# Splitting weight blocks one block ahead, in place of two, in the attention stretches of a two-model fp32 kernel

## The chip, the cores and the metric

One Trainium2 chip, one core in use. The metric is the device time of one execution in microseconds (us); lower is better. The kernel before was run three times; the median counts.

## The reference, cut to what matters

Two small transformer models of two layers each run one after the other on 256 tokens of width 1024, in fp32. Each layer of the first model computes

```
h = x @ w_in                                  # dq dk dv sq sk sv iq ik iw ga gb
ya = rms_norm(diff_attention(dq, dk, dv))     # softmax minus lambda times softmax
yb = dsa_attention(sq, sk, sv, top 64 keys by the index scores of iq, ik, iw)
mix = (sigmoid(ga)*(ya @ w_bd) + sigmoid(gb)*(yb @ w_bs)) @ w_o
x = layer_norm(ALPHA*x + mix);  x = layer_norm(ALPHA*x + experts(x) + ple)
```

and each layer of the second model

```
p = rms_norm(x) @ w_in                        # mla, moba, retention inputs, three gates
mix = (sum over mla, moba, ret of sigmoid(g)*(o @ w_branch)) @ w_out
x = x + mix;  x = x + square(relu(rms_norm(x) @ w_up)) @ w_down
```

The attentions are short chains of scores, softmax, transposes of the probabilities, and the product with the values. The gate products (`ga`, `gb`, `g0`, `g1`, `g2`), `sv`, and the branch products have no part in a softmax and can be done while one runs.

## The kernel before

**Weight blocks.** All weights are laid out as one stream of blocks of at most 128 x 2048 fp32 numbers (1 MB), numbered in the order of their use; the number is `i`. Each block is fetched by SyncE's queue into a buffer: `ring0` to `ring2` in the stretches of interest. Except for the expert weights a block is then *split* into a high and a low part, so that three fast matmul passes give an fp32 product: ScalarE (ACT) casts it to `WSh` (L2190), VectorE (DVE) subtracts to get `WSl` (L1562), each in two halves of 1024 columns. There are three pairs of `WSh` and `WSl` (`PAIRS`), so the split of block i waits until TensorE (PE) has read block i-3. A buffer is free for its next fetch as soon as its split is done. The product of block i on PE waits for both halves of its `WSl` (`pe.wait_ge(lo_done, "block", i)`), and takes some 5.5 to 6 us.

**The order of work.** A planner (`Plan`) writes one list of steps: fetch, split, product, softmax and so on. Every engine walks that list from its head to its end and takes out its own part of each step, so that an engine's instructions are in the order of the list and none overtakes another. `take` marks the use of block i; it first calls `ahead`, which adds the splits of the blocks after it, and only then the caller adds the product of block i:

```
    def ahead(self, i, spec):
        ...
        ahead = [] if order is None else [j for j in range(i + 1, min(i + 4, len(order))) if not self.is_raw(order[j])][:min(2 + raw, self.limit)]
        for j in [i] + ahead:
            self.prepare(j, spec)
```

`raw` is true in the experts only, and a block that is split already is not split again. With `self.limit` at 3, its value in these stretches, every `take(i)` adds one split, that of block i+2.

**The attention stretches.** `attend` adds the steps of one attention: scores of the first 128 queries, `soft` (mask, maximum, exponential, scaling on DVE and ACT), scores of the second 128, the transposes `turn_p`, `weighted`. Between them `fill(n)` takes n products off the list `todo`. In layer 0 of the first model the list goes, from the first transposes on, with "split j" as before:

```
turn ST | split 16, gate 14 | turn DT, scores diff 0, soft diff 0, mix | split 17, gate 15
scores diff 1, turn_p, soft diff 1, mix, weighted diff 0 | split 18, sv 16 | split 19, sv 17
turn_p, scores dsa 0, weighted diff 1, soft dsa 0 | split 20, gate 18 | turn_split oa
split 21, gate 19 | scores dsa 1, turn_p, soft dsa 1, weighted dsa 0
split 22, branch 20 | split 23, branch 21 | turn_p | split 24, gate 22 | weighted dsa 1 | ...
```

Layer 1 has the same list. In the second model's layers the stretch begins with gate products 284 and 285 after the first mla scores; the moba attention has ret_gate 289 behind its first softmax, then

```
soft moba 0 | flat_split o0 | split 291, ret_gate 289 | split 292, branch 290
scores moba 1, turn_p, soft moba 1, weighted moba 0 | split 293, branch 291 | split 294, gate 292 | ...
turn_split o2, shifted_split o2 | split 302, gate 300 | split 303, gate 301 | split 304, branch 302
```

`lend` puts further buffers (`A0`, `A1`, `YA` ...) into the list of fetch buffers once the dsa attention of the first model is through.

Of the kernel before, what the change touches and what calls it, by code (L numbers as in the profile page):

```python
# [100 lines left out]
class Plan:  # L101
# [255 lines left out]
    def first_layer(self, l):  # L357
# [34 lines left out]
        self.pace = 0  # L392
        gates = self.gates("w_in", l, "ga", W1["ga"], src)
        self.todo.extend([*gates[:2], *self.wide("w_in", "sv", l, 0, W1["sv"], 512, src), *gates[2:]])
        self.turn("ST", l, 16, P)
        self.fill()
        self.no_more_than(0)
# [24 lines left out]
        fa = self.use("FA", "pe")  # L422
        self.turn_split("ob", l, 4, o=self.now("O"), fa=fa)
        self.fill(9)
        blocks = self.branch("w_branch_dsa", l, "ob", "gb", fa)
        blocks[0]()
        self.add("merged", l=l, stage=1, last="ob", h=0, fa=None)
# [144 lines left out]
    def second_layer(self, l):  # L572
# [59 lines left out]
        def ret_gate(j):  # L632
            i = self.take((w, (l,), 0, KD, W2["rg"] + 256 * j, W2["rg"] + 256 * (j + 1)))
            self.add("ret_gate", l=l, c=j, i=i, u=self.bank("dve"), src=src)
            self.release(i)
        self.todo.extend(self.gates(w, l, "g0", W2["g0"], src))
        self.todo.extend([lambda: ret_gate(0), lambda: ret_gate(1)])
        self.attend("mla", l, 8, (2, 1, 1))
        self.turn("MT", l, 16, P)
        self.fill(1)  # L640
# [25 lines left out]
        fa = self.use("FA", "pe")  # L666
        self.turn_split("o2", l, 4, o=o, fa=fa)
        self.fill(9)
        blocks = self.branch("w_branch_ret_2", l, "o2", "g2", fa)
        blocks[0]()  # L670
        self.add("merged", l=l, stage=2, last="o2", h=0, fa=None)
# [1903 lines left out]
```

## Time and profile before

| | |
|---|---|
| median of three runs | 1835.52 us (1835.51 to 1837.29) |
| the profiled execution, device time | 1833.96 us |
| its span in the profile | 1832.1 us |
| PE busy | 1785.3 us (97%) |
| DVE busy | 1131.1 us (62%) |
| ACT busy | 858.6 us (47%) |
| mean share of the 16 DMA engines, stretch 95 to 155 us | 0.35 |

The span is that of the profiled execution; the device time beside it has 1.9 us around the span. All rows below are of that one execution, in microseconds from the span's start. PE is nearly always busy, so the share alone says little; what counts is who makes PE wait, and in which stretch.

### The profile page before, as it was taken

How to read it: one execution, taken by the hardware profiler on the slowest of the kernel's cores; microseconds unless marked ns; L12 is line 12 of the kernel's file. 1: busy time of each engine (PE TensorE's matmuls, PEld its weight loads, DVE VectorE, ACT ScalarE, POOL GpSimd, SP SyncE). 2: the span in 40 equal slices, each digit the busy share in tenths (PEclk: the TensorE clock that was granted, in tenths of full speed). 3: DMA queues.
4: the chain of work that ended last, by engine and by line, in shares of the span. 5: the costliest groups of instructions: out<-in, count | busy, mean ns of one | idle time of the engine just before them, and what ended most of it. 6: DMA issues, size and time to landing. Idle time of an engine off the chain costs nothing.

```text
span 1832.1 us, 28760 instructions
## 1 busy us (share of the span) xinstructions
PE 1785.3 (97%) x11812; PEld 1447.6 (79%) x11812; DVE 1131.1 (62%) x2074; ACT 858.6 (47%) x1508; POOL 66.4 (4%) x76
## 2 busy tenths in 40 slices
PE   9999999999899999999989999999999999999998
PEld 8889875555688998555558899988888889988887
DVE  6986763332778768423247776775557577675555
ACT  5554532232445545223235564455554555345554
POOL 2000000000000000000000000000010000000001
PEclk9999999999999999999999999999999999999999
DMA  8437579999643575999985334455554533355552
GB/s 305 159 112 291 188 278 421 421 420 421 231 169 119 206 294 196 388 421 421 421 322 189 139 121 167 151 181 187 186 196 158 198 134 132 138 191 185 184 188 89
DMA packets 61050, 426.59 MB, mean 233 GB/s; under 512 B 6960, under 2 KB 7104, under 8 KB 11888
## 3 DMA queue, kind: packets, MB, share of 16 engines
q1 hardware_dynamic: 59760, 421.65, 60.7%
q8 instruction: 96, 1.57, 0.3%
q0 software_dynamic: 432, 1.82, 0.3%
q10 hardware_dynamic: 720, 1.19, 0.2%
q14 instruction: 42, 0.34, 0.1%
HBM read 423.59 MB, written 1.05 MB: 232 GB/s over the span
## 4 chain that ended last, share of the span: by engine, by line
PE 81%; DVE 14%; ACT 3%; issue 1%; POOL 1%; DMA 0%; DVEq 0%; POOLq 0%; ACTq 0%
PE bank L1163 63%; PE scp L1163 14%; DVE WSl L1562 5%; ACT SC L2248 1%; PE bank L1428 1%; DVE sm L1720 1%; DVE scp L1718 1%; POOL sm L2451 1%; ACT WSh L2190 1%; PE bank L1314 1%; PE bank L1287 1%; PE bank L1261 1%; DVE XB L1828 1%; DVE sm L1511 1%; DVE TMP L1705 0%
## 5 line engine op out<-in xcount | busy, mean ns | idle before, releaser
L1562 DVE TENSOR_TENSOR WSl<-ring,WSh 128x1024 fp32r<-128x1024 f32 (+4 forms) x404 | 462.8, 1188 | 151.7 <-ACT WSh L2190 151.2
L2190 ACT CAST WSh<-ring 128x1024 fp32r<-128x1024 f32 (+4 forms) x404 | 390.2, 1021 | 147.7 <-PE scp L1163 80.4
L1163 PE MATMUL bank<-XB,WSh 128*128 128x256 f32 (+1 forms) x1920 | 433.6, 315 | 3.0 <-DVE GT L1843 1.6
L1163 PE MATMUL bank<-XB,WSl 128*128 128x256 f32 x1216 | 331.7, 281 | 0.0
L1163 PEld LDWEIGHTS bank<-XB,WSh 128*128 128x128 f32 x1920 | 311.0, 191 | 22.9 <-DVE WSl L1562 2.7
L1163 PE MATMUL bank<-WSh,XB 128*128 128x512 f32 (+4 forms) x1088 | 311.8, 367 | 4.8 <-DVE WSl L1562 3.1
L1163 PEld LDWEIGHTS bank<-XB,WSl 128*128 128x128 f32 x1216 | 231.4, 190 | 6.5 <-DVE XB L1828 0.6
L1163 PEld LDWEIGHTS bank<-WSh,XB 128*128 128x128 f32 x1088 | 198.6, 188 | 35.0 <-DVE WSl L1562 4.0
L1163 PE MATMUL bank<-WSl,XB 128*128 128x512 f32 (+4 forms) x544 | 198.3, 365 | 0.0
L2060 DVE SCALAR_TENSOR_TENSOR TMP<-TMP,bank 128x128 f32<-128x128 f32 x64 | 18.4, 288 | 279.0 <-ACT TMP L2378 279.0
L1163 PE MATMUL scp<-WSh,FA 128*128 128x512 f32 x512 | 159.1, 389 | 0.0
L2382 ACT COPY WSF<-bank 128x256 f32<-128x256 f32 x64 | 23.8, 372 | 210.2 <-PE bank L1163 210.2
L1163 PE MATMUL bank<-FA,WSh 128*128 128x256 f32 x640 | 116.6, 284 | 0.7 <-DVE FA L1772 0.7
L1163 PEld LDWEIGHTS bank<-WSl,XB 128*128 128x128 f32 x544 | 102.5, 188 | 13.4
L1163 PEld LDWEIGHTS scp<-WSh,FA 128*128 128x128 f32 x512 | 96.1, 188 | 19.6
L1163 PEld LDWEIGHTS bank<-FA,WSh 128*128 128x128 f32 x640 | 99.6, 192 | 2.4 <-issue 2.4
L1163 PE MATMUL scp<-WSl,FA 128*128 128x512 f32 x256 | 99.6, 389 | 0.0
L1163 PE MATMUL bank<-WSh,FA 128*128 128x512 f32 (+1 forms) x336 | 94.8, 364 | 0.0
L1163 PE MATMUL bank<-FA,WSl 128*128 128x256 f32 x320 | 90.5, 283 | 0.0
L2248 ACT ACTIVATE SC<-scp,sm 128x256 f32<-128x256 f32 (+1 forms) x128 | 52.1, 419 | 62.5 <-DVE sm L1722 61.5
L1163 PE MATMUL bank<-A,WSF 128*64 128x256 f32 x640 | 74.2, 382 | 0.9 <-ACT WSF L2373 0.9
L1163 PEld LDWEIGHTS bank<-WSh,FA 128*128 128x128 f32 x336 | 60.7, 189 | 9.9
(315 smaller groups left out, 2436.0 us busy)
## 6 DMA issues: line engine op xcount, KB each, us to landing
ring<-wts SPq DMA_DIRECT2D x222, 1024.0 KB, 4.8
A<-wts SPq DMA_DIRECT2D x64, 1024.0 KB, 14.1
V<-wts SPq DMA_DIRECT2D x30, 1024.0 KB, 15.3
WSF<-wts SPq DMA_DIRECT2D x24, 1024.0 KB, 16.5
SC<-wts SPq DMA_DIRECT2D x16, 1024.0 KB, 16.0
PT<-wts SPq DMA_DIRECT2D x14, 1024.0 KB, 16.8
H<-wts SPq DMA_DIRECT2D x12, 1024.0 KB, 16.5
ring<-wts SPq DMA_DIRECT2D x8, 584.0 KB, 5.4
```

Of the source, the lines that this page charges most:

```text
L1163: return nc.tensor.matmul(dst, lhsT, rhs, start=start, stop=stop)
L1261: last = nc.tensor.transpose(bank[u % 4][0:s.w, j * P:(j + 1) * P], src, ident)
L1287: last = nc.tensor.transpose(bank[u % 4][:, j * P:(j + 1) * P], src(t, c), ident)
L1314: last = nc.tensor.transpose(bank[u % 4][:, (j - s.first) * P:(j - s.first + 1) * P], p_at(j // nk)[:, j % nk * P:(j % nk + 1) * P], ident)
L1428: last = nc.tensor.transpose(bank[u % 4][:, f * P:(f + 1) * P], SE[s.e % 2][:, f * P:(f + 1) * P], ident)
L1511: nc.vector.bn_stats(st[:, at:at + 6], src[:, g, c * chunk:(c + 1) * chunk]).then_inc(*dve_done.inc())
L1562: nc.vector.tensor_tensor(lo[:, c], buf[:, c], hi[:, c].bitcast(F32), ALU.subtract).then_inc(*lo_done.inc(("block", i)))
L1718: nc.vector.tensor_tensor(v, v, mask.unsqueeze(1).broadcast_to([P, 4, kl - m0]), ALU.add).then_inc(*dve_done.inc())
L2060: nc.vector.scalar_tensor_tensor(h, h, 1.0, v[:, :, 0, :], ALU.add, ALU.mult).then_inc(*dve_done.inc())
L2190: nc.scalar.copy(hi[:, c], buffers[s.buffer][:, c]).then_inc(*hi_done.inc(("half", i, k)))
L2248: ins = nc.scalar.activation(SC[:, h, 0:kl], scp[:, h, 0:kl], ACT.Exp, bias=nb[t][:, h:h + 1], scale=SCALE[s.name], accum_out=zs[t][:, h:h ...
L2382: nc.scalar.copy(SE[s.e % 2], bank[u % 4][:, 0:DE]).then_inc(*act_done.inc(("bank", u), ("SE", l, s.e)))
```

## The change

Four lines. At the start of the attention stretch of each layer of both models `self.limit` goes to 1, and goes back to 3 ahead of the last branch products. In between, `take(i)` adds the split of block i+1, in place of that of block i+2, ahead of the product of block i. The first `take` of a stretch adds none, since its i+1 is split already; the first one behind it adds two. Fetches stand in the list just ahead of their split and move with it. Nothing is computed otherwise.

```
@@ first_layer
         gates = self.gates("w_in", l, "ga", W1["ga"], src)
         self.todo.extend([*gates[:2], *self.wide("w_in", "sv", l, 0, W1["sv"], 512, src), *gates[2:]])
+        self.limit = 1
         self.turn("ST", l, 16, P)
...
         self.turn_split("ob", l, 4, o=self.now("O"), fa=fa)
         self.fill(9)
+        self.limit = 3
         blocks = self.branch("w_branch_dsa", l, "ob", "gb", fa)
@@ second_layer
         self.todo.extend([lambda: ret_gate(0), lambda: ret_gate(1)])
+        self.limit = 1
         self.attend("mla", l, 8, (2, 1, 1))
...
         self.turn_split("o2", l, 4, o=o, fa=fa)
         self.fill(9)
+        self.limit = 3
         blocks = self.branch("w_branch_ret_2", l, "o2", "g2", fa)
```

## Rows read from the trace of the kernel before

**Rows 1.** Attention stretches: length, busy PE, PEld, DVE, ACT, POOL, clock, DMA share.
```profile
95.00:155.00 60.00, 57.77 (x452) 52.44 (x449) 50.08 (x96) 35.97 (x96) 2.07 (x2) 1.00 0.35 121
565.00:632.00 67.00, 64.04 (x505) 58.74 (x504) 57.01 (x111) 38.23 (x99) 2.02 (x2) 1.00 0.35 126
1044.00:1168.00 124.00, 122.70 (x1061) 118.61 (x1062) 90.26 (x139) 61.05 (x128) 2.03 (x2) 1.00 0.35 128
1476.00:1600.00 124.00, 122.35 (x1060) 118.10 (x1058) 90.37 (x138) 61.07 (x127) 2.03 (x2) 1.00 0.36 128
```

**Rows 2.** Timeline of DVE, first model's layer 0: start us, us, instruction, [idle before].
```profile
115.49 0.69 DVE L1783 TENSOR_TENSOR O<-bank,sm 128x512 f32<-128x512 f32 x1 [1.23 <-POOL sm L2451]
116.10 4.62 DVE L1562 TENSOR_TENSOR WSl<-ring,WSh 128x1024 fp32r<-128x1024 f32 x4
120.64 0.88 DVE L1511 BATCH_NORM_STATS2 sm<-bank 128x6 f32<-128x128 f32 x4
...
129.93 2.36 DVE L1562 TENSOR_TENSOR WSl<-ring,WSh 128x1024 fp32r<-128x1024 f32 x2
...
136.04 0.68 DVE L1767 COPY PT<-bank 128x512 f32<-128x512 f32 x1
...
145.35 2.36 DVE L1562 TENSOR_TENSOR WSl<-ring,WSh 128x1024 fp32r<-128x1024 f32 x2
```

**Rows 3.** Timeline of PE, same stretch.
```profile
105.33 0.47 PE L1163 MATMUL bank<-WSh,XB 128*128 128x512 f32 x1
...
116.32 1.03 PE L1314 MATMUL bank<-CST,SC 128*128 128x128 f32 x8
...
118.38 2.05 PE L1163 MATMUL bank<-V,PT 128*128 128x128 f32 x16
...
126.81 0.48 PE L1163 MATMUL bank<-XB,WSh 128*128 128x256 f32 x2
...
133.80 1.09 PE L1314 MATMUL bank<-CST,SC 128*128 128x128 f32 x8
...
136.78 1.09 PE L1163 MATMUL bank<-PT,V 128*64 128x128 f32 x16 [0.82 <-DVE PT L1767]
137.81 0.50 PE L1163 MATMUL bank<-FA,WSh 128*128 128x256 f32 x2
...
149.42 1.04 PE L1314 MATMUL bank<-CST,SC 128*128 128x128 f32 x8
151.83 1.25 PE L1314 MATMUL bank<-CST,SC 128*128 128x128 f32 x8 [1.38 <-DVE H L1843]
```

**Rows 4.** Timeline of DVE, second model's layer 0.
```profile
1094.76 2.35 DVE L1562 TENSOR_TENSOR WSl<-ring,WSh 128x1024 fp32r<-128x1024 f32 x2
...
1110.73 2.36 DVE L1562 TENSOR_TENSOR WSl<-ring,WSh 128x1024 fp32r<-128x1024 f32 x2
...
1173.54 4.73 DVE L1562 TENSOR_TENSOR WSl<-ring,WSh 128x1024 fp32r<-128x1024 f32 x4 [0.26 <-ACT WSh L2190]
```

**Rows 5.** Timeline of PE, second model's layer 0.
```profile
1094.39 0.47 PE L1163 MATMUL bank<-FA,WSh 128*128 128x256 f32 x2 [0.33 <-DVE FA L1772]
...
1110.32 0.40 PE L1163 MATMUL bank<-XB,WSh 128*128 128x256 f32 x2
...
1173.73 0.40 PE L1163 MATMUL bank<-XB,WSh 128*128 128x256 f32 x2
```

**Rows 6.** Weight fetches: KB each, median us from issue to landing.
```profile
ring<-wts SPq DMA_DIRECT2D x222, 1024.0 KB, 4.8
```

**Rows 7.** Busy time and granted clock (PEclk) around a long idle stretch of PE.
```profile
476.00:481.00 5.00, 0.63 (x6) 0.20 (x2) 4.12 (x11) 0.06 (x1) 1.04 (x2) 0.97 0.39 126
...
482.00:488.00 6.00, 6.00 (x30) 6.00 (x31) 4.41 (x9) 5.12 (x10) 0.00 (x0) 0.54 0.02 5
```

**Rows 8.** Timeline of PE: sixteen transposes at either clock.
```profile
83.44 1.91 PE L1261 MATMUL bank<-CST,A 128*128 128x128 f32 x16
...
481.87 3.65 PE L1287 MATMUL bank<-CST,H 128*128 128x128 f32 x16 [5.24 <-ACT H L2341]
```

More of the change, by code:

```diff
@@ L394, in first_layer @@
         self.todo.extend([*gates[:2], *self.wide("w_in", "sv", l, 0, W1["sv"], 512, src), *gates[2:]])
+        self.limit = 1
         self.turn("ST", l, 16, P)
@@ L424, in first_layer @@
         self.fill(9)
+        self.limit = 3
         blocks = self.branch("w_branch_dsa", l, "ob", "gb", fa)
@@ L637, in second_layer @@
         self.todo.extend([lambda: ret_gate(0), lambda: ret_gate(1)])
+        self.limit = 1
         self.attend("mla", l, 8, (2, 1, 1))
@@ L668, in second_layer @@
         self.fill(9)
+        self.limit = 3
         blocks = self.branch("w_branch_ret_2", l, "o2", "g2", fa)
```

## The prediction

> **What bounds the kernel now.** I first read busy time by stretch. In the four attention stretches PE is busy 57.77 of 60, 64.04 of 67, 122.70 of 124 and 122.35 of 124 us [rows 1]. So PE waits there 2.2 + 3.0 + 1.3 + 1.6 = 8.1 us in all, and no new order of the same work can save more than this. DVE is busy 50.08 of the first 60 us, in a chain of short softmax steps that depend on PE and ACT. The reader is to see two queues that are both nearly full: PE stays fed only because products whose splits are ready fill the time of the softmax. The second view is the timeline of DVE, for when each `WSl` is ready [rows 2, 4]; the third, that of PE, for when each product starts [rows 3, 5].
>
> **How a moved split is timed.** From the change on, the split of block j stands where that of block j+1 stood: behind the same softmax instructions, ahead of the same product. Every engine keeps the list's order, so the new split j ends about when the old split j+1 ended. The old start of product j on PE is known too. Where the old end of split j+1 is earlier than the old start of product j, nothing is lost; where it is later, PE waits for the difference. So the question is which products directly follow the product before them on PE, while their new split stands behind a softmax on DVE. I went through all of them: twelve moved splits in each layer of the first model, eighteen in each of the second.
>
> **First model, layer 0, first loss.** `sv` is two blocks, 16 and 17, that follow each other on PE from 105.33 to 116.32 us [rows 3]; the second starts half way, at 110.9. Its split comes now in the place of block 18's. DVE reaches that place after the softmax and mix of the second 128 queries and the scaling of the first output (L1783, which starts at 115.49 after waiting 1.23 for POOL). Splits 18 and 19 ran there in one go, 4.62 us from 116.10, so the first of them was done at 116.10 + 2.31 = 118.4 [rows 2]. Product 17 then starts at 118.4 in place of 110.9: **+7.5 us**, in which PE has nothing else, as its queue is in order. Block 16 itself, in the place of 17, comes at the old time, early enough.
>
> **Second loss.** Everything behind product 17 on PE moves by 7.5: transposes, dsa scores, the weighted product of the second queries. That last one ended at 118.38 + 2.05 = 120.43 [rows 3] and DVE's statistics of it started at 120.64 [rows 2], so DVE now waits for PE, and the dsa softmax behind it moves by 7.5 as well. Behind that softmax stands now split 19, in the place of split 20, which ended at 129.93 + 2.36 = 132.3 [rows 2]: now 139.8. Product 19 started at 126.81 [rows 3], 5.5 before the old end of that place: it starts at 126.8 + 7.5 + 5.5 = 139.8, **+5.5**, and PE stands 13.0 behind.
>
> **Third loss, and what is given back.** PE's transposes at 133.80 take 1.09 for eight, so DVE can copy the first four out at 134.35; it did so only at 136.04, behind split 21 [rows 2, 3]. Now split 20 in its place is long done, so the copy runs at 134.35 + 13.0 = 147.35, and DVE is 11.3 behind, not 13.0. With it the second dsa softmax and the place of split 22, which ended at 145.35 + 2.36 = 147.7 [rows 2]: now split 21, at 159.0. Branch products 20 and 21 ran from 137.81 to 149.42 + some 0.1, 5.9 us each, so 21 started at 143.7 [rows 3]. So it moves by 15.3. After it PE no longer waits 1.38 for DVE to empty a bank before the last transposes at 151.83 [rows 3], for PE itself is the later one. That leaves 15.3 - 1.4 = **13.9 us** per layer. The gate products behind are one product each with the split of the next beside it, 2 x 1.2 us of DVE and a cast of 2 us on ACT against 6 us on PE, and I find no further late one. Nothing gives the time back: PE is the engine that sets the end from there on. Layer 1 has the same list, and its stretch the same shape [rows 1]: 2 x 13.9 = 27.8.
>
> **Second model, layer 0.** The mla attention has blocks 284 and 285 split in advance; block 287 comes at about its need, worth 0.3 us at most. Branch product 290 started at 1094.39, and the place of split 291, behind the moba softmax, ended at 1094.76 + 2.35 = 1097.1: **+2.7**. Gate 292 started at 1110.32, the place of split 293 ended at 1110.73 + 2.36 = 1113.1: **+2.8**. Gate 301 started at 1173.73, and the place of split 302 behind `shifted_split` is the first half of 4.73 us from 1173.54, which ended at 1175.9: **+2.2** [rows 4, 5]. Each of these places hangs on work of PE just before, so the shifts add up: 7.7 with 0.3 for block 287 makes 8.0, and the same list in layer 1: 2 x 8.0 = 16.0.
>
> **What costs nothing.** The fetch of a block waits for the split three before it, which is later now, by up to a product and a softmax. A fetch lands in 4.8 us [rows 6], and its own split comes at least two products, 11 us, after; DMA is at a share of 0.35 [rows 1]. The fetches that go into `A0` and so on go into them one block earlier; this turns the order of the buffers by one in the experts. I take nothing for it, with 1 us either way. Going back to 3, two splits stand ahead of one branch product of 5.9 us: casts of 2 us each on ACT, 2.35 each on DVE, about 6 us, the first done after 3.5, in time for the next product. The first `take` of a stretch without a split frees 2.35 us of DVE, where DVE then waits for PE: no gain.
>
> **The clock.** The new idle stretches of PE are 7.5 and 5.5 us long in each layer of the first model (the third is 15.3 less the 12.2 by which PE is behind once its wait of 0.82 for DVE at 136.78 is gone, so 3.1). The trace of before has an idle stretch of 5.24 us ahead of 481.87: the granted clock was 0.97 in the mean up to 481, so full until near the end, and 0.54 from 482 to 488, so half for nearly all of it and for some 6.8 us altogether [rows 7, 8]. Sixteen transposes took 3.65 us there and 1.91 at full clock [rows 8], so half clock loses about half of the time it lasts. If the clock falls some 4.7 us into the wait of 7.5, then 2.8 of the 6.8 us lie in the wait and 4.0 under product 17: 2.0 lost. In the wait of 5.5 it would be 0.8 and 6.0: 3.0 lost, and as the length is close to the single case seen I count half, 1.5. Between nothing and 3.4 each, I take 3.5 per layer, **7.0** together.
>
> The Trainium skill (TensorE: Matmul & The Clock Gate, Part 1: The HAM clock gate) says that half clock is the default and sustained activity releases it. Rows 7 agree, with 0.54 after the idle stretch. By that rule both waits would be paid for, 2 x 5.0 = 10.0 in place of 7.0; without it the term is nothing.
>
> **The sum.** 27.8 + 16.0 + 7.0 = 50.8 us. The span of 1832.1 becomes 1882.9, the profiled execution's 1833.96 becomes 1884.8, and the median of the runs, 1.6 above it, 1835.5 + 50.8 = 1886.3. I say 1886.
>
> **The rivals.**
> - *Only the first wait of a chain counts* (10 in 100). After product 17, DVE and ACT have slack in which they run ahead, so that places 20 and 22 are reached sooner than I move them. For it: DVE waits in places for ACT and POOL. Against it: the place of split 20 hangs on PE's weighted product, seen to follow within 0.3 us. Then 2 x 7.5 + 8 + 2 = 25, to 1861.
> - *More than my list* (10 in 100): the clock falls in the short waits as well, or the turned buffers make the first splits behind the experts wait for a fetch. With 3.4 for each of four long waits in place of 7.0, and 3 more late splits of 2.5: 1886 + 6.6 + 7.5 = 1900.
> - *Faster* (3 in 100): the split that is taken from in front of softmax work frees DVE sooner, and PE's waits of 0.82 and 1.38 for DVE [rows 3] go in both layers of the first model: -4.4, to 1831. This decides only if the place at 116.10 is reached before 110.9 - 2.3 = 108.6, that is 7.5 us sooner. Nothing that is moved stands between 102 and 116 on DVE but one split that is exchanged for another, so I see no way.
> - *The change doesn't bite* (3 in 100): the late splits are hidden by work that I took for dependent, or the limit has no effect as blocks stay split ahead. Then 1835, within 0.2%. Against it: with the limit at 1 the slice in `ahead` holds one block, and the surplus of one is used up at the first `take`.
> - *My sum* keeps 74 in 100.
>
> Below 1874 lie the last two, most of the first and a case in which neither clock nor one of the smaller losses shows; above 1898 about half of the second. The range 1872 to 1898 leaves out 2 in 10. A measurement of this kernel tells 0.2%, 3.7 us, from no change. Slower by more: 93 in 100; within: 3; faster: 4, with a little for what I do not see.
>
> **What would show it.** Right: in the timeline of PE two waits for DVE `WSl` in each layer of the first model, 7.5 and 5 to 6 us long, ahead of the second half of `sv` and of the last `ga` gate, a third of some 3 ahead of the second branch block; three of 2 to 3 us in each of the second; clock at half behind the long ones; the experts and the mlp as long as before. Wrong: waits of PE for `WSl` that sum to less than 20 us, DVE at the dsa softmax at its old distance from product 16, or a change in the experts' length of over 3 us.

## The result, and the profile after

The change makes the kernel slower: 1896.85 us (median of four runs, 1895.84 to 1897.01) against 1835.51, +61.3 us. The ratio is 1.0334, with a 95% interval of 1.0319 to 1.0349. The forecast was 1886 with a range of 1872 to 1898: the direction and the waits behind it came out, the size lies near the upper end of the range, 10.9 us above the number given (61.3 in place of 50.8 us slower). The profiled execution has a span of 1895.0 us, against 1832.1: +62.9.

The total of waits of PE is the first view to open. Columns: us in total, times, longest us. First the kernel before, then the changed one:

```profile
PE bank L1163 <- DVE WSl L1562: 3.1, 2, 1.9
```

```profile
PE bank L1167 <- DVE WSl L1566: 51.8, 15, 7.5
PE bank L1291 <- ACT H L2345: 11.0, 2, 5.8
```

Waits for `WSl` have grown from 3.1 us to 51.8; the row of ACT `H` is as it was. Lines are four or fewer further down than before (L1163 is now L1167, L1562 is L1566). PE's timeline tells where the new waits are. First model, layer 0, to be held against [rows 3]:

```profile
119.94 0.80 PE L1167 MATMUL bank<-WSh,XB 128*128 128x512 f32 x1 [7.47 <-DVE WSl L1566]
...
131.29 0.48 PE L1167 MATMUL bank<-XB,WSh 128*128 128x256 f32 x2
...
143.28 0.80 PE L1167 MATMUL bank<-XB,WSh 128*128 128x256 f32 x2 [5.12 <-DVE WSl L1566]
...
164.73 0.62 PE L1167 MATMUL bank<-FA,WSh 128*128 128x256 f32 x2 [3.30 <-DVE WSl L1566]
...
173.73 0.48 PE L1167 MATMUL bank<-XB,WSh 128*128 128x256 f32 x2
```

And the second model's layer 0, against [rows 5]:

```profile
1138.68 0.58 PE L1167 MATMUL bank<-FA,WSh 128*128 128x256 f32 x1 [3.11 <-DVE WSl L1566]
...
1160.05 0.50 PE L1167 MATMUL bank<-XB,WSh 128*128 128x256 f32 x2 [2.67 <-DVE WSl L1566]
...
1225.78 0.51 PE L1167 MATMUL bank<-XB,WSh 128*128 128x256 f32 x2 [2.05 <-DVE WSl L1566]
```

These are products 17, 19, 21, 290, 292 and 301, the six that the prediction named, and the other two layers have the same six (7.37, 5.12, 3.74 and 3.11, 2.24, 2.06). The twelve sum to 47.4 us. The other three of the fifteen, 4.4 us, lie outside the attention stretches: 2.72 at the start-up (1.94 before), 1.51 early in the second model (1.20 before) and a new one of 0.21. DVE's timeline in the first layer stands against [rows 2]:

```profile
117.53 4.62 DVE L1566 TENSOR_TENSOR WSl<-ring,WSh 128x1024 fp32r<-128x1024 f32 x4
131.57 0.89 DVE L1515 BATCH_NORM_STATS2 sm<-bank 128x6 f32<-128x128 f32 x4 [9.42 <-PE bank L1167]
140.87 2.36 DVE L1566 TENSOR_TENSOR WSl<-ring,WSh 128x1024 fp32r<-128x1024 f32 x2
...
153.00 0.69 DVE L1771 COPY PT<-bank 128x512 f32<-128x512 f32 x1 [5.94 <-PE bank L1318]
...
162.31 2.36 DVE L1566 TENSOR_TENSOR WSl<-ring,WSh 128x1024 fp32r<-128x1024 f32 x2
```

The reader is to see one chain that runs back and forth. The place behind the softmax is reached at 117.53, 1.43 later than before, as the whole trace is from its start-up on. PE waits for it; then DVE waits 9.42 for PE's weighted product; then PE waits for DVE at the next place. Each engine is idle while the other works.

The other part of the loss is the granted clock. Busy PE and PEld, DVE, ACT, POOL, clock, DMA share, around the first wait and around the one of 3.11 us:

```profile
112.40:120.00 7.60, 0.13 (x2) 0.07 (x1) 6.23 (x20) 3.00 (x4) 1.05 (x1) 0.81 0.00 0
120.00:124.00 4.00, 4.00 (x10) 3.13 (x11) 2.15 (x2) 0.00 (x0) 0.00 (x0) 0.50 0.74 264
124.00:128.00 4.00, 4.00 (x22) 3.32 (x21) 0.00 (x0) 0.97 (x2) 0.00 (x0) 1.00 0.65 260
...
1135.50:1138.70 3.20, 0.09 (x2) 0.03 (x1) 3.20 (x5) 3.20 (x5) 0.00 (x0) 0.85 0.02 5
1138.70:1147.30 8.60, 8.60 (x50) 8.47 (x51) 3.48 (x4) 0.81 (x1) 0.00 (x0) 0.66 0.69 244
```

Product 17, the second half of `sv`, took 7.5 us in place of 5.5, and branch product 290 took 8.5 in place of 5.9. So a wait of only 3.11 us was followed by half clock as well. But it is not always so. The same wait in the other layer, 3.11 again, was followed by full clock, and one of 2.24 by half:

```profile
1582.91 0.51 PE L1167 MATMUL bank<-FA,WSh 128*128 128x256 f32 x2 [3.11 <-DVE WSl L1566]
```

```profile
1582.90:1592.00 9.10, 9.09 (x72) 8.05 (x72) 5.55 (x8) 1.43 (x2) 0.00 (x0) 1.00 0.64 230
...
1601.00:1604.00 3.00, 2.72 (x15) 2.72 (x16) 3.00 (x5) 0.67 (x1) 0.00 (x0) 0.66 0.54 175
```

Of the six waits in the second model, half clock followed those of 3.11, 2.05 and 2.24, and full clock those of 2.67, 3.11 and 2.06. The length of the wait alone does not decide it; what else does is not shown. Nor did the clock fall at one fixed time. Short windows in the waits of 7.47, 5.12, 3.30 and 3.11 us show the moment; the clock was 1.00 just before each of them:

```profile
117.00:118.00 1.00, 0.00 (x0) 0.00 (x0) 1.00 (x2) 0.00 (x0) 0.00 (x0) 0.59 0.00 0
...
141.00:142.00 1.00, 0.00 (x0) 0.00 (x0) 1.00 (x1) 1.00 (x2) 0.00 (x0) 0.53 0.00 0
...
164.00:165.00 1.00, 0.27 (x2) 0.27 (x3) 1.00 (x2) 1.00 (x2) 0.00 (x0) 0.98 0.00 0
...
1137.00:1138.00 1.00, 0.00 (x0) 0.00 (x0) 1.00 (x2) 1.00 (x3) 0.00 (x0) 0.88 0.00 0
```

A mean of 0.59 over one us is 0.82 us at half, so the clock fell at 117.2; the others give 141.1, 165.0 and 1137.8. Counted from the start of each wait that is 4.7, 2.9, 3.5 (just behind the wait's end) and 2.2 us.

How far the changed kernel is behind, taken at the same matmul of both traces:

| at | before | after | behind |
|---|---|---|---|
| gate 14, start of the first stretch | 86.15 | 87.58 | 1.4 |
| gate 22, its end | 153.12 | 173.73 | 20.6 |
| first gate of layer 1's stretch | 561.57 | 583.74 | 22.2 |
| its end | 628.24 | 669.21 | 41.0 |
| gate 284, second model | 1045.94 | 1087.01 | 41.1 |
| `w_out` | 1191.01 | 1244.64 | 53.6 |
| its layer 1, gate | 1477.37 | 1531.03 | 53.7 |
| `w_out` | 1623.07 | 1685.88 | 62.8 |

The four stretches lose 19.2, 18.8, 12.5 and 9.1 us, 59.6 in all. The rest is 3.3, nearly all in two places outside the stretches: 1.4 at start-up and 1.6 between the first two, at 264 us. But for that 1.6, experts and mlp take as long as they did. Both places stood at half clock for a while (0.83 in the mean from 10 to 20 us, 0.79 from 264 to 272) and not in the trace of before. Neither needs the change. Of the eleven traces taken here only two have half clock at the start-up, which is the same program in all. At the second place the trace of the run that adds useless matmuls to the kernel before has it too (near 245 us, where its program is still that of before). Whether the change makes the second more likely is not shown.

### The profile page after: what moved, and what is told of

It reads as the page before. It is cut to its first block, busy times and chain, and to the rows that moved or that the text cites. A ratio compares the mean times of both kernels' runs of the same rounds, so it can differ in the third digit from the quotient of the medians.

```text
span 1895.0 us, 28742 instructions
## 1 busy us (share of the span) xinstructions
PE 1804.1 (95%) x11812; PEld 1463.8 (77%) x11812; DVE 1131.4 (60%) x2074; ACT 859.0 (45%) x1508; POOL 66.7 (4%) x76
## 4 chain that ended last, share of the span: by engine, by line
PE 81%; DVE 13%; ACT 4%; issue 1%; POOL 1%; DMA 0%; DVEq 0%; POOLq 0%; ACTq 0%
PE bank L1167 64%; PE scp L1167 14%; DVE WSl L1566 4%; ACT SC L2252 2%; DVE sm L1724 1%; PE bank L1432 1%; DVE scp L1722 1%; ACT WSh L2194 1%; PE bank L1265 1%; PE bank L1318 1%; POOL sm L2455 1%; PE bank L1291 1%; DVE sm L1515 0%; DVE SC L1736 0%; DVE XB L1832 0%
## 5 line engine op out<-in xcount | busy, mean ns | idle before, releaser
L1566 DVE TENSOR_TENSOR WSl<-ring,WSh 128x1024 fp32r<-128x1024 f32 (+3 forms) x400 | 457.5, 1187 | 158.6 <-ACT WSh L2194 158.3
L1167 PE MATMUL bank<-XB,WSh 128*128 128x256 f32 (+1 forms) x1920 | 440.7, 318 | 22.5 <-DVE WSl L1566 19.3
L2194 ACT CAST WSh<-ring 128x1024 fp32r<-128x1024 f32 (+3 forms) x400 | 385.5, 1020 | 137.4 <-PE scp L1167 80.1
L1167 PEld LDWEIGHTS bank<-XB,WSh 128*128 128x128 f32 x1920 | 316.5, 194 | 43.6 <-DVE WSl L1566 23.8
L1167 PE MATMUL bank<-WSh,XB 128*128 128x512 f32 (+4 forms) x1088 | 317.6, 372 | 20.9 <-DVE WSl L1566 19.3
L1167 PE MATMUL bank<-XB,WSl 128*128 128x256 f32 x1216 | 334.9, 284 | 0.0
L1167 PEld LDWEIGHTS bank<-WSh,XB 128*128 128x128 f32 x1088 | 202.4, 192 | 53.0 <-DVE WSl L1566 21.5
L1167 PEld LDWEIGHTS bank<-XB,WSl 128*128 128x128 f32 x1216 | 234.6, 193 | 6.5 <-DVE XB L1832 0.6
L1167 PE MATMUL bank<-WSl,XB 128*128 128x512 f32 (+4 forms) x544 | 201.0, 369 | 0.0
L1167 PE MATMUL scp<-WSh,FA 128*128 128x512 f32 x512 | 159.1, 389 | 0.0
L1167 PE MATMUL bank<-FA,WSh 128*128 128x256 f32 x640 | 122.0, 293 | 13.3 <-DVE WSl L1566 13.3
L1167 PEld LDWEIGHTS bank<-FA,WSh 128*128 128x128 f32 x640 | 103.9, 200 | 15.4 <-DVE WSl L1566 14.1
L1167 PEld LDWEIGHTS bank<-WSl,XB 128*128 128x128 f32 x544 | 104.5, 192 | 13.6
L1167 PEld LDWEIGHTS scp<-WSh,FA 128*128 128x128 f32 x512 | 96.1, 188 | 19.6
L1167 PE MATMUL scp<-WSl,FA 128*128 128x512 f32 x256 | 99.6, 389 | 0.0
L1167 PE MATMUL bank<-WSh,FA 128*128 128x512 f32 (+1 forms) x336 | 94.7, 364 | 0.0
L1167 PE MATMUL bank<-FA,WSl 128*128 128x256 f32 x320 | 92.8, 290 | 0.0
L2320 ACT ACTIVATE GT<-bank 128x512 f32<-128x512 f32 x40 | 24.0, 600 | 123.2 <-PE bank L1167 123.2
L1167 PE MATMUL bank<-A,WSF 128*64 128x256 f32 x608 | 71.4, 382 | 0.9 <-ACT WSF L2377 0.9
```

What stands on the lines that cost most here:

```text
L1167: return nc.tensor.matmul(dst, lhsT, rhs, start=start, stop=stop)
L1566: nc.vector.tensor_tensor(lo[:, c], buf[:, c], hi[:, c].bitcast(F32), ALU.subtract).then_inc(*lo_done.inc(("block", i)))
L2194: nc.scalar.copy(hi[:, c], buffers[s.buffer][:, c]).then_inc(*hi_done.inc(("half", i, k)))
L2320: nc.scalar.activation(GT[:, 2 * s.c:2 * s.c + 2, :], fm(u), ACT.Tanh, scale=0.5).then_inc(*act_done.inc(("bank", u), ("gate", s.g, l, s.c)))
```

## The experiments

**One model at a time.**

```
 first only:   the two limits in second_layer taken out
 second only:  the two limits in first_layer taken out
```

> The limit of one block ahead in the first model's layers alone. Account A (each late split costs its own wait, in its own place, and the places don't meet): the changed kernel stood 41 us behind at the start of the second model's attention, so this one is 41 us slower than before, 1877, with PE's waits for WSl in the first model at 7.5, 5.1 and 3.3 to 3.7 us per layer and none of 2 us or more in the second. Rival B (a cost that is common to both, such as the turned order of the fetch buffers): more than 45 or less than 35.

> The limit of one block ahead in the second model's layers alone. Account A: 21.8 us slower than before, 1857, with waits for WSl of 3.1, 2.7 and 2.1 us in its first layer, 3.1, 2.2 and 2.1 in its second; with the run of the first model alone the two differences sum to 61 to 63. Rival B: the sum is off by more than 5 us.

Measured beside a median of 1834.61 for the kernel before: the first model alone 1875.74, +41.1, ratio 1.0228 (1.0210 to 1.0245); the second alone 1857.52, +22.9, ratio 1.0123 (1.0106 to 1.0140). The sum is 64.0 against 61.3 for both, within the 5 us set. PE's waits, first model alone and second alone:

```profile
PE bank L1165 <- DVE WSl L1564: 35.3, 9, 7.5
```

```profile
PE bank L1165 <- DVE WSl L1564: 18.9, 9, 3.1
```

The losses are local and add up.

**Block 17 alone put back.**

```
-[:min(2 + raw, self.limit)]
+[:min(2 + raw, self.limit + (i + 2 in EARLY))]      # EARLY = (17, 152)
```

> The changed kernel, but block 17 (the second half of sv), and its like in layer 1, is split one product earlier, ahead of the softmax of the second 128 queries, so behind block 16's split in one go. Account A: the wait of 7.5 us goes in both layers and with it one stretch of half clock of 6.8 us, of which some 4 us lay under the product (2 us lost); DVE's softmax starts 2.35 us later, which gives 1 to 2.4 back. Net 7 to 9 per layer, 14 to 18 us faster than the changed kernel: 1879 to 1883. Rival C (the softmax chain on DVE sets the length, and PE's wait only shows it): the chain gets longer by 2.35 per layer, so no faster than the changed kernel or slower, 1897 to 1902.

Measured: 1882.09, ratio 1.0255 (1.0238 to 1.0273), +47.5 over before where the changed kernel has +61.3. PE in layer 0:

```profile
116.81 0.60 PE L1319 MATMUL bank<-CST,SC 128*128 128x128 f32 x4
118.59 0.63 PE L1319 MATMUL bank<-CST,SC 128*128 128x128 f32 x4 [1.18 <-DVE O L1788]
...
134.05 0.58 PE L1168 MATMUL bank<-XB,WSh 128*128 128x256 f32 x1 [5.12 <-DVE WSl L1567]
```

The wait of 7.47 is gone, a new one of 1.18 for DVE has come, because the split taken to the front holds the softmax up, and the second wait is what it was, 5.12. So some 7 us per layer came back, at the lower end of what was expected, and a split ahead of the softmax is not free but costs less than it saves. That the softmax chain alone sets the length (rival C) is refuted.

**Busy waits.** The changed kernel with useless matmuls ahead of the late products.

```
+def filler(u, n):
+    pe.wait_ge(dve_done, "rows")
+    bank_free(u)
+    for _ in range(n):
+        mm(bank[u % 4][:, 0:256], PICK[:, 0:1].broadcast_to([P, P]), PR[:, 0:256], True, True)
...
+if i in FILLER and s.kind in ("wide", "gate", "branch"):   # {17: 48, 19: 33, 21: 20, 152: 48, ...}
+    filler(..., FILLER[i])
```

> The changed kernel with matmuls that no result uses, put on PE ahead of the twelve late products (48, 33 and 20 or 22 of 256 columns in each layer of the first model, 19, 15 or 12 and 11 in the second, 0.14 us each), so that PE is busy for most of each wait, and the waits themselves stay. Account D (about 20 of the 61 us are half clock that the waits bring about): the low stretches behind the waits go, the waits stay within 0.5 us, and the time falls by 14 to 18 us to 1879 to 1883. Rival E (the half clock has another cause, or its cost is small as I had it, 7 us): the time falls by 0 to 7, 1890 to 1897.

Measured: 1883.32, ratio 1.0263 (1.0246 to 1.0280), +48.7 over before, so 12.6 us less than the change without them, with less than half of the time at half clock. The mean clocks tell that: 1 less the mean clock, divided by 0.5, is the part of the span at half. For the changed kernel that is (1 - 0.981)/0.5 x 1895.0 = 72 us, here 30, before 18.

```profile
core 0: 1883.1 us, clock 0.992
```

The product still started at the same moment (first row: the filler; second: product 17):

```profile
112.28 5.76 PE L1168 MATMUL bank<-PR,PICK 128*128 128x256 f32 x48
119.92 0.59 PE L1168 MATMUL bank<-WSh,XB 128*128 128x512 f32 x1 [1.88 <-DVE WSl L1575]
```

In the other eleven places too, filler and remaining wait together last as long as the wait did, within 0.3 us. So the clock, and not the waits, gave these 12.6 us. They lie a little short of the 14 to 18 expected and clearly above the 7 of rival E. Some half clock was left: behind this wait of 1.88 it was at a mean of 0.57 from 120 to 124, while behind the one of 1.78 in the other layer it stayed full.

**All twelve late blocks put back**, the other 48 moved splits left at one block ahead (`EARLY` with all twelve), and **the reverse**, one block ahead only through the mla attention, where no product was seen to be late.

> The changed kernel, but all twelve late blocks are split one product earlier, together with the block ahead of them; the other moved splits stay at one block ahead. Account A (the loss is in these twelve places and nowhere else): the waits for WSl go, what is left is DVE's softmax that starts one split later in each layer of the first model, 2.35 us each, as the run with block 17 alone showed some 2: 1835 to 1842. Rival B (a loss common to one block ahead): over 1845.

> The kernel before with one block ahead only through the mla attention of the second model (blocks 286 to 289 and their like in layer 1), where I found at most 0.3 us of lateness. Account A: no difference, within 1.5 us of before. Rival F (any block that is split later costs something, or a softmax without a split in front of it gains): more than 3 us either way.

Measured beside 1834.52: all put back 1838.01, ratio 1.0016 (1.0007 to 1.0025); mla only 1834.97, ratio 1.0003 (0.9994 to 1.0012), which is no difference. So the loss sits in the twelve places, but for some 3.5 us. In the profiled execution, 2.3 us longer than that of before, PE's waits sum to 40.8 us against 38.7. The waits for `WSl` are back at 2.9. Those of 1.38 and 1.28 for DVE `H` are gone, and others have come or grown, as with block 17: `PT` from 2.1 to 3.8, `O` from nothing to 2.3. By the account that is a softmax on DVE that starts one split later.

```profile
PE bank L1168 <- DVE PT L1772: 3.8, 3, 1.7
PE bank L1168 <- DVE WSl L1567: 2.9, 2, 2.1
PE bank L1319 <- DVE O L1788: 2.3, 2, 1.2
```

**None ahead** (`self.limit = 0` in place of 1).

> No block ahead in the same stretches: each block is split directly ahead of its own product. Account A: every product of the stretches waits for its own split, some 3.4 us (a cast of 1 us, two halves of 1.2 us on DVE), 10 products in each layer of the first model and 17 in each of the second, and up to 8 more where a softmax stands in front of a product that now goes ahead of it: 54 x 3.4 + some 60 = 240, with half clock 260 to 300 over before, 2100 to 2140. Rival C (DVE's softmax chain is what counts, and PE catches up behind it): less than 150 over before.

Measured: 2241.65, +407 us, ratio 1.2216 (1.2194 to 1.2238). The direction is that of the account, but its number was far too low.

```profile
PE bank L1167 <- DVE WSl L1566: 304.2, 56, 11.8
```

```profile
core 0: 2240.0 us, clock 0.916
```

The waits sum to 304 in place of 240. Behind another gate a product waits 4.0 us and not 3.4 (the split stands behind the emptying of the gate before on ACT); behind a softmax it waits up to 11.8. With the 3.1 us of before taken off, the waits explain 301 of the 407 us. The mean clock makes it (1 - 0.916)/0.5 x 2240 = 376 us at half clock, and the part of it that runs under products and not in waits is the likely source of the remaining 106; no run fills the waits here to show it. The expectation had 20 to 60 us for the clock: the same miss as in the prediction, the clock behind short waits was counted too low.

**Towards a faster kernel.** The same filler in the kernel before, whose two longest waits of PE are ahead of the transposes of ln2 and at0 [rows 7, 8].

```
+if s.name in ("ln2", "at0") and s.j == 0:
+    filler(u, 36)
```

> The kernel before with 36 matmuls of 256 columns that no result uses, on PE ahead of the first transposes of ln2 and at0, where PE waits 5.2 and 5.8 us for ACT H and the granted clock falls to half for 6.8 us. Account D: both low stretches go, some 3 us each: 6 us faster than before, 1829, faster than both kernels. Rival E (the half clock has another cause, or the time behind these waits is set by DVE): within 2 us of before.

Measured: 1838.75 (1833.86 to 1842.07), ratio 1.0015 (1.0006 to 1.0024): slower, against both expectations.

```profile
480.81 7.07 PE L1163 MATMUL bank<-PR,PICK 128*128 128x256 f32 x36 [2.65 <-issue]
487.72 1.91 PE L1295 MATMUL bank<-CST,H 128*128 128x128 f32 x16
```

The filler could not start before 480.81. A conditional part of the program that is skipped (`overflow`, a branch on a flag) stands ahead of it on PE, and PE issued nothing for 2.65 us of which the trace names no releaser. Then the filler ran at half clock for most of its length (0.50 from 480 to 484, 0.68 from 484 to 488) and took 7.07 us in place of 5, and the transposes came at 487.72 in place of 481.87, of which 1.5 us had been lost earlier in this execution. So it was split: 16 matmuls ahead of the branch, 6 behind it.

> The kernel before with matmuls that no result uses on PE in the same two waits, now split: 16 of 256 columns (2.2 us) directly behind the last scatter, where PE stood idle in the other filler run too, and 6 (0.8 us) ahead of the transposes, in place of 36 there, which began only 2.7 and 4.1 us into the wait, ran at half clock and held the transposes up by some 6 us. Account D: PE is idle for less than 2.5 us at a time, the low stretches of 6.8 us go, and the time falls by 3 to 6 us, to 1829 to 1832, below both kernels. Rival E: within 2 us of before.

Measured: 1833.40 (1832.15 to 1834.51) beside 1835.66, ratio 0.9989 (0.9980 to 0.9998).

```profile
476.43 2.19 PE L1163 MATMUL bank<-PR,PICK 128*128 128x256 f32 x16
480.09 0.96 PE L1163 MATMUL bank<-PR,PICK 128*128 128x256 f32 x6 [1.48 <-issue]
481.73 3.42 PE L1295 MATMUL bank<-CST,H 128*128 128x128 f32 x16 [0.68 <-ACT H L2350]
```

The same stretch in columns (busy PE, PEld, DVE, ACT, POOL, clock, DMA share and GB/s):

```profile
476.60:480.00 3.40, 2.01 (x16) 1.80 (x16) 3.15 (x8) 0.00 (x0) 0.46 (x1) 1.00 0.51 177
480.00:484.00 4.00, 3.23 (x17) 3.06 (x18) 1.89 (x4) 2.56 (x5) 0.58 (x2) 0.67 0.05 14
```

The transposes start on time, at 481.73. The clock still fell (0.67 from 480 to 484), but it was 0.90 from 484 on and full from 488. At the same place in layer 1 it did not fall at all. First before, then with the split filler:

```profile
958.00:962.00 4.00, 4.00 (x21) 4.00 (x20) 2.39 (x5) 3.18 (x6) 0.65 (x1) 0.50 0.21 64
```

```profile
958.00:962.00 4.00, 3.40 (x28) 3.23 (x26) 2.57 (x6) 3.40 (x7) 0.65 (x1) 1.00 0.22 64
```

The gain of 2.3 us is less than the 3 to 6 expected, and only just above the 2 of rival E. It is the lowest time of all kernels here, but by 0.1%, which counts as no difference.

## Why the prediction was right, and where it was not

- *How a moved split is timed*: right. "The new split j ends about when the old split j+1 ended" gave all twelve late products and no other, which the run with the twelve put back and the run on mla alone bear out.
- *First loss*, 7.5: 7.47 and 7.37. *Second*, 5.5: 5.12 in both layers. *Third*: PE was to wait 3.1, it waited 3.30 and 3.74. In the second model 2.7, 2.8 and 2.2 were 3.11, 2.67 (2.24 in layer 1) and 2.05. In sum 47.4 measured against 2 x 16.1 + 2 x 7.7 = 47.6. The 0.3 for block 287 did not come.
- *What is given back*: right. The waits of 0.82 and 1.38 [rows 3] and their like in layer 1 (4.3 us) are gone. With them the waits explain 47.4 - 4.3 = 43.1 of the 62.9 us; the prediction had 27.8 + 16.0 = 43.8.
- *The clock*: this is the term that was mis-sized. I took 7.0, for the two longest waits in each layer of the first model only. What is left of the span's difference is 62.9 - 43.1 = 19.8. The products behind the waits show most of it. For the four long waits the 7.0 held: their products took 7.2 us longer than before. To the eight short waits the prediction gave nothing, and their products took 8.8 us longer. The 3.0 at start-up and at 264 us do not need the change. The filler run gave 12.6 of the 16.0 under the products back.

| waits, us | their products longer by, us |
|---|---|
| 7.47, 5.12; layer 1: 7.37, 5.12 | 2.0, 2.0; 1.4, 1.8 |
| 3.30; layer 1: 3.74 | 1.6; 1.3 |
| second model: 3.11, 2.67, 2.05 | 2.6, 0.1, 1.6 |
| its layer 1: 3.11, 2.24, 2.06 | 0, 1.5, 0.1 |

- *The step that failed* is "the clock falls some 4.7 us into the wait", drawn from one idle stretch of 5.24 us [rows 7, 8], by which only waits longer than that were charged. It was also read wrongly. The stretch began at 481.87 - 5.24 = 476.63 and the clock fell at 480.7, so 4.1 us into it; 4.7 counts from the edge of the row, at 476.00. In place of one delay the runs show 4.7, 2.9, 3.5 and 2.2 us in one trace, and half clock behind five of the eight short waits. That 7.0 fits the long waits is in part luck: the second wait was charged half of 3.0 for doubt, and its products lost 2.0 and 1.8 as the clock fell earlier than assumed.
- *The rule*: by the Trainium skill (TensorE: Matmul & The Clock Gate, Part 1: The HAM clock gate), half clock is the default and sustained activity releases it, so both long waits would have been paid for. The trace agrees: half clock followed all four of them. The prediction's estimate by that rule was 10.0; they cost 7.2.
- *What costs nothing*: borne out. No wait for a fetch appeared and the experts kept their length but for the half clock at 264 us, although the fetch buffers are turned by one.
- *The rivals*: that only the first wait counts fell, with 5.12 and 3.3 us behind it; faster and no change fell with the result. "More than my list" was partly what came: half clock behind the short waits, behind five of eight, with no further late split.

## What to carry to other kernels

How far ahead work is prepared has to be judged by what stands between it and its use in each engine's own order, and not by a count of blocks: one block ahead cost next to nothing in 48 of 60 places, and 2.1 to 7.5 us in the twelve where the split came late on VectorE, most of them behind a softmax, while TensorE had little more to do than the product before. To price such a move, take the old end of the slot into which the work goes and the old start of its consumer, follow the delay once around the engines, and then add the clock: here that second term was 16.0 us to 43.1 of waits, and waits of TensorE of 2 to 4 us were followed by half clock in five of eight cases.

## What the runs showed of the hardware that was not expected

- Half clock followed waits of TensorE of 3.11 us (mean clock 0.66 over the next 8.6 us), 2.24 and 2.05 us (0.66 at the start of either product) and, in the filler run, of 1.88 us (0.57 over the next 4 us). Full clock followed others of 3.11, 2.67 and 2.06 us. The trace of the second model alone has the same six waits and the same three of them with half clock, so this repeats from one execution to another.
- Where a skipped conditional stood on TensorE, the engine issued nothing for 2.65 and 4.13 us; with the filler split around it, for 1.48 and 1.51. In the kernel before, waits for ACT of 5.24 and 5.75 us cover these places. That the conditional is the cause is argued from its place; no run takes it out.
